# Projection products moved into the expert pairs, expert places given up early, token places permuted

## The edit

The projection of token tile t is done in pair 9 + t, between the turning of the hidden values and the output products, in the two accumulator banks of the other pair; ScalarE and VectorE copy its halves out in the same pair, to expert place t. Places 0 to 4 are not filled again from the 100th tile on, places 17 to 20 from the 144th and 21 to 24 from the 168th, so 20, 16 and then 12 places are refilled. Gate halves 0 to 3 are made in pairs 12 and 13 and the rest in pair 14. 36 filler matmuls stand where the projection was followed by 5. The first tile's expert rows are added with both terms of the first half of the columns before the second. And a token's place within an expert is permuted: the s-th token is put at place 4 (s mod 16) + s div 16 of the first 64, and mirrored in the second 64.

```diff
-    PROJ_SPLIT = 10
+    PROJ_SPLIT, PROJ_FROM, TAIL_FILL = 7, 9, 36
+    LAST_FILL = {**{t: 100 for t in range(TILES)}, **{17 + k: 144 + 24 * (k // 4) for k in range(8)}}
+    GATE_SPLIT = {FIXED - 4: range(0, 2), FIXED - 3: range(2, 4)}
...
+        slot_at = mask[:, 0:P]
...
+        def pj_bank(t):
+            return 2 + 2 * ((PROJ_FROM + t + 1) % 2)
...
+        place, guest_of, landings = {}, {}, {}
+        freed = []
+        for m, n in enumerate(taken):
+            if m < SLOTS_E + EXTRA:
+                place[n], guest_of[n] = m, None
+            else:
+                while m >= LAST_FILL.get(place[taken[freed[0]]], PAIRS * EG):
+                    freed.pop(0)
+                guest_of[n] = freed.pop(0)
+                place[n] = place[taken[guest_of[n]]]
+            landings[n] = 16 * (sum(place[k] == place[n] for k in taken[:m]) + 1)
+            if place[n] < SLOTS_E:
+                freed.append(m)
...
-            if n >= SLOTS_E + EXTRA:
-                sp.wait_ge(used_e, chunk_used(n - SLOTS_E - (EXTRA if n < 2 * SLOTS_E + EXTRA else 0)))
+            if guest_of[n] is not None:
+                sp.wait_ge(used_e, guest_of[n] // 2 + 1)
...
+            def project(i):
+                t = i - PROJ_FROM
+                if not t:
+                    pe.wait_ge(lo_j, 2)
+                pe.wait_ge(ya_e, i)
+                pe.wait_ge(yd_e, i)
+                for half in range(2):
+                    for k in range(2):
+                        for x, w in ((0, 0), (0, 1), (1, 0)):
+                            mm = pe.matmul(acc[0:ROWS[t], pj_bank(t) + half, :], p_half(x, t)[:, k, :],
+                                           (wj_hi, wj_lo)[w][:, k, 512 * half:512 * half + 512],
+                                           start=(k + x + w == 0), stop=(k == 1 and x == 1))
+                    mm.then_inc(pj_done, 1)
...
+                if PROJ_FROM <= i < PROJ_FROM + TILES:
+                    project(i)
...
-            for t in range(TILES):
-                for half in range(2):
-                    if t >= 2:
-                        pe.wait_ge(pj_dve if half else pj_act, t - 1)
...
-            keep_busy(5, 3)
+            keep_busy(TAIL_FILL, 3)
...
+                gate_halves(GATE_SPLIT.get(i, ()))
...
-            gate_halves(range(5, 8))
...
-                                  io128.unsqueeze(1).broadcast_to([P, TILES, P]), ALU.is_equal)
+                                  slot_at.unsqueeze(1).broadcast_to([P, TILES, P]), ALU.is_equal)
...
+                for j, s in ((0, 0), (1, 0), (0, 1), (1, 1)) if not u else ((0, 0), (0, 1), (1, 0), (1, 1)):
...
+            rows = iota[:, 0:SLOTS].rearrange("p (b a) -> p a b", b=4)
+            spread = slot_at[:, :].rearrange("p (c a b) -> p c a b", c=2, b=4)
+            dve.tensor_copy(spread[:, 0, :, :], rows)
+            dve.tensor_scalar(spread[:, 1, :, :], rows, -1.0, float(P - 1), ALU.mult, ALU.add)
```

More of the change, by code:

```diff
@@ L306, in pj @@
         def pj(t):
-            return raw_e[:, t, :] if t < PT else xT[:, :, :].rearrange("p k r -> p (k r)")
+            return raw_e[:, t, :]
+        def pj_bank(t):
+            return 2 + 2 * ((PROJ_FROM + t + 1) % 2)
         def part(at, n):
@@ L519, in trunk @@
             sem("h_turned"), sem("h_hi"), sem("h_lo"), sem("gate_done"), sem("gate_act"), sem("h_final"), sem("st_y"))
+        a14, a15 = EG * (FIXED - 2), EG * (FIXED - 1)
+        taken = [*range(a14), *range(a14, a14 + 8), *range(a15, a15 + 8), *range(a14 + 8, a15), *range(a15 + 8, a15 + EG)]
+        place, guest_of, landings = {}, {}, {}
[11 more added lines that the diff above has]
+                freed.append(m)
         def slot_of(n):
-            return n if n < SLOTS_E + EXTRA else (n - EXTRA) % SLOTS_E
+            return place[n]
         def landed(n):
-            return 16 if n < SLOTS_E + EXTRA else 16 * ((n - EXTRA) // SLOTS_E + 1)
+            return landings[n]
         def tile_in(slot):
@@ L539, in output_used @@
             return i * CHUNKS + CHUNKS + (4 if i == FIXED - 2 else 0)
-        def chunk_used(n):
-            return CHUNKS * (n // EG) + (n % EG) // 2 + 1
         def expert_tile(sp, e, q, slot, landing):
@@ L603, in late_sync @@
                 sp.dma_start(ptok(t)[0:ROWS[t], :], a["p"][t * P:t * P + ROWS[t], :]).then_inc(ld_p, 16)
-            a14, a15 = EG * (FIXED - 2), EG * (FIXED - 1)
-            last_tiles = [*range(a14, a14 + 8), *range(a15, a15 + 8), *range(a14 + 8, a15), *range(a15 + 8, a15 + EG)]
-            for n in [*range(PRELOADED, a14), *last_tiles]:
+            for n in taken[PRELOADED:]:
                 fixed_tile(sp, n)
@@ L712, in finish_pair @@
                     pe.wait_ge(yd_e, i - 1)
+                if PROJ_FROM < i <= PROJ_FROM + TILES:
+                    pe.wait_ge(pj_act, i - PROJ_FROM)
+                    pe.wait_ge(pj_dve, i - PROJ_FROM)
                 outputs(slots_of(i), i % 2, weights_of(i))
+            def project(i):
[11 more added lines that the diff above has]
+                    mm.then_inc(pj_done, 1)
             pe.wait_ge(ld_xg[0], 16)
@@ L763, in late_tensor @@
             more_pairs(pe, n, pair)
-            pe.wait_ge(lo_j, 2)
             pe.wait_ge(ya_e, FIXED)
             pe.wait_ge(yd_e, FIXED)
-            for t in range(TILES):
-                for half in range(2):
-                    if t >= 2:
-                        pe.wait_ge(pj_dve if half else pj_act, t - 1)
[L773 to L778, removed]
             def turn_h(u):
@@ L794, in late_tensor @@
             pe.wait_ge(moe_done, 1)
-            pe.wait_ge(pj_act, TILES)
-            pe.wait_ge(pj_dve, TILES)
             for u in range(TILES):
@@ L859, in late_scalar @@
                 turned_hidden(i)
+                if PROJ_FROM <= i < PROJ_FROM + TILES:
+                    t = i - PROJ_FROM
+                    act.wait_ge(pj_done, 2 * t + 1)
+                    act.activation(pj(t)[0:ROWS[t], 0:512], acc[0:ROWS[t], pj_bank(t), :], ACT.Copy).then_inc(pj_act, 1)
                 if i >= 2:
@@ L870, in late_scalar @@
             turned_hidden(i)
-            gate_halves(range(0, 3))
+            gate_halves(range(4, 6))
             silu(i + 1, hidden_used(i + 1))
-            gate_halves(range(3, 5))
+            gate_halves(range(6, 8))
             act.wait_ge(sent_e[i % 2], 16 * (i // 2))
@@ L892, in late_scalar @@
             more_pairs(act, n, pair)
-            for t in range(TILES):
-                act.wait_ge(pj_done, 2 * t + 1)
-                act.activation(pj(t)[0:ROWS[t], 0:512], acc[0:ROWS[t], 4 * (t % 2), :], ACT.Copy).then_inc(pj_act, 1)
             act.activation(ss_f[0:1, TILES:TILES + 1], neghalf[0:1, 0:1], ACT.Sigmoid)
@@ L1108, in late_vector @@
                 tokens(i + 1)
+                if PROJ_FROM <= i < PROJ_FROM + TILES:
+                    t = i - PROJ_FROM
+                    dve.wait_ge(pj_done, 2 * t + 2)
+                    dve.tensor_copy(pj(t)[0:ROWS[t], 512:D], acc[0:ROWS[t], pj_bank(t) + 1, :]).then_inc(pj_dve, 1)
                 if i >= 2:
@@ L1142, in late_vector @@
             more_pairs(dve, n, pair)
-            for t in range(TILES):
-                dve.wait_ge(pj_done, 2 * t + 2)
-                dve.tensor_copy(pj(t)[0:ROWS[t], 512:D], acc[0:ROWS[t], 4 * (t % 2) + 1, :]).then_inc(pj_dve, 1)
             def add_experts(u):
@@ L1152, in add_experts @@
                 dve.wait_ge(ld_rows[u % 4], 16 + 16 * (u // 4 + 1))
[L1153 to L1159, removed]
+                for j, s in ((0, 0), (1, 0), (0, 1), (1, 1)) if not u else ((0, 0), (0, 1), (1, 0), (1, 1)):
+                    hh = h[0:rows, t, 512 * s:512 * s + 512]
+                    ins = dve.tensor_tensor(hh, hh, ysum[0:rows, u % 4, j, 512 * s:512 * s + 512], ALU.add)
+                    if j:
+                        ins.then_inc(y_added, 1)
+                    elif s or not u:
                         link(ins)
@@ L1175, in gated @@
                     dve.wait_ge(pj_act, TILES)
-                    dve.wait_ge(pj_dve, TILES)
                     for half in range(2):
```

## The program it belongs to

```python
h = h + _hier_moe(_rms(h, g_ffn), ...)      # 32 experts: group of 8 by top-1, two experts in it
    # per expert e:  a, b = split(x @ w_ei[e]);  y += gate[:, e] * ((silu(a) * b) @ w_eo[e])
h = h + sigmoid(_rms(h, g_ple) @ w_ple_gate) * (pe @ w_ple_proj)
```

## Baseline

| | |
|---|---|
| time, median of 3 | 979.54 us (977.26 to 979.7) |
| profiled execution, its own time | 979.22 us |
| its span | 977.4 us |
| TensorE busy | 898.3 us (92%) |
| VectorE, ScalarE, GpSimd busy | 477.0, 359.0, 203.1 us |
| chain that ended last | PE 35%, DMA 15%, DVE 4%, issue 1%, ACT 1% |
| of it | `raw_e<-in_w_ei` 12%, L677 6%, L805 5%, L693 3%, L775 1% |

### Its profile

How to read it: one execution, slowest core, us unless ns; L and a number is a source line. 1 busy time by engine, 2 the same in 40 slices (tenths; PEclk the granted TensorE clock), 3 DMA queues, 4 the chain that set the end, 5 groups by cost and what they waited for, 6 DMA issues and landing times.

```text
span 977.4 us, 13114 instructions
## 1 busy us (share of the span) xinstructions
PE 898.3 (92%) x4571; PEld 616.4 (63%) x4571; DVE 477.0 (49%) x1162; ACT 359.0 (37%) x840; POOL 203.1 (21%) x305
## 2 busy tenths in 40 slices
PE   8999999999999899999879999989997777778998
PEld 8987878787887666645556778863332222223786
DVE  3573473737465589838787646541111112115552
ACT  4533443424243488843346523201111112114321
POOL 1241320404040144485600010010111011100100
PEclk9999999999999999999999999899999999999999
DMA  7434242332221511101412277889999999993511
GB/s 214 141 113 136 65 135 84 116 87 64 86 66 44 186 36 32 31 2 66 162 33 75 51 248 290 289 313 371 418 417 419 418 418 417 417 416 161 194 47 51
DMA packets 80086, 179.10 MB, mean 183 GB/s; under 512 B 16850, under 2 KB 32260, under 8 KB 80020
## 3 DMA queue, kind: packets, MB, share of 16 engines
q1 hardware_dynamic: 71556, 160.27, 45.3%
q0 software_dynamic: 7424, 17.98, 5.0%
q10 hardware_dynamic: 1040, 0.00, 0.1%
HBM read 163.92 MB, written 21.64 MB: 190 GB/s over the span
## 4 chain that ended last, share of the span: by engine, by line
PE 35%; DMA 15%; DVE 4%; issue 1%; ACT 1%; SPq 0%; DVEq 0%; ACTq 0%; POOLq 0%
DMA raw_e<-in_w_ei 12%; PE acc L677 6%; PE acc L805 5%; PE acc L1400 4%; PE acc L1437 4%; PE acc L693 3%; PE acc L1550 2%; PE tp L1383 2%; DMA raw_e<-in_w_eo 2%; PE acc L775 1%; PE acc L1511 1%; PE acc L1613 1%; PE tp L1534 1%; PE tp L666 1%; DMA xg<-hn_rows,src_row 1%
## 5 line engine op out<-in xcount | busy, mean ns | idle before, releaser
L1400 PE MATMUL acc<-whi,lhi 128*128 128x512 f32 (+2 forms) x432 | 168.8, 391 | 3.6 <-DVE wlo L1872 3.5
L1400 PE MATMUL acc<-whi,llo 128*128 128x512 f32 (+2 forms) x432 | 165.8, 384 | 0.0
L1400 PE MATMUL acc<-wlo,lhi 128*128 128x512 f32 (+2 forms) x432 | 165.8, 384 | 0.0
L677 PE MATMUL acc<-raw_e,xT 128*64 128x512 f32 x500 | 119.0, 605 | 29.3 <-DMA raw_e<-in_w_ei 27.8
L677 PEld LDWEIGHTS acc<-raw_e,xT 128*64 128x64 f32 x500 | 36.5, 138 | 107.5 <-issue 105.6
L1656 ACT ACTIVATE whi<-raw,gcol 128x512 fp32r<-128x512 f32 (+2 forms) x96 | 61.7, 690 | 114.8 <-issue 113.1
L1400 PEld LDWEIGHTS acc<-whi,lhi 128*128 128x128 f32 x432 | 81.3, 188 | 21.7 <-DVE wlo L1872 5.8
L1400 PEld LDWEIGHTS acc<-whi,llo 128*128 128x128 f32 x432 | 81.2, 188 | 16.7
L1400 PEld LDWEIGHTS acc<-wlo,lhi 128*128 128x128 f32 x432 | 81.4, 188 | 15.5
L1872 DVE SCALAR_TENSOR_TENSOR wlo<-raw,gcol,whi 128x512 fp32r<-128x512 f32 (+2 forms) x96 | 64.8, 717 | 47.3 <-ACT whi L1656 47.2
L1083 DVE TENSOR_TENSOR gg<-acc,gg 128x256 f32<-128x256 f32 x16 | 6.8, 425 | 133.8 <-ACT gg L828 133.8
(11 more groups left out here) (269 smaller groups left out, 1510.6 us busy)
## 6 DMA issues: line engine op xcount, KB each, us to landing
raw_e<-in_w_ei SPq DMA_DIRECT2D x125, 512.0 KB, 16.0
raw_e<-in_w_eo SPq DMA_DIRECT2D x64, 512.0 KB, 16.4
raw<-in_w_in SPq DMA_DIRECT2D x40, 512.0 KB, 3.5
raw<-in_w_out SPq DMA_DIRECT2D x8, 512.0 KB, 5.9
wp_raw<-in_w_ple_gate SPq DMA_DIRECT2D x8, 512.0 KB, 12.7
raw_e<-y_rows SPq DMA_DIRECT2D x4, 1024.0 KB, 8.6
va_rows<-raw POOLq DMA_DIRECT2D x12, 256.0 KB, 3.1
vh<-va_rows SPq DMA_DIRECT2D x8, 384.0 KB, 3.5
```

What stands on the lines that cost most here:

```text
L677: mm = pe.matmul(acc[rows, 0, :], xT[:, 2 * c + k, rows], tile_in(slots[2 * c + b])[:, 512 * k:512 * k + 512], start=(c == 0 and k == 0), ...
L1400: mm = pe.matmul(bank, x, W[w], start=(kk == 0 and x is hi and w == 0), stop=(kk == c.kt - 1 and x is lo))
```

## Forecast, written ahead of the run

The prediction took the expert pairs to be bound by the DMA engines, at 417 GB/s. Its terms, 3.8 (projection) + 0.5 (order of additions) + 3.5 (permutation) = 7.8 us, gave 971.7 us, range 966 to 976.5.

## Timing with the edit

The kernel now needs 0.69% less time.

The kernel takes 971.75 us (median of 20 runs, 967.51 to 976.59), against 979.12 us before (20 runs, 974.74 to 981.74). The ratio is 0.9931, with a 95% interval from 0.9914 to 0.9947, so 5 to 8 us less. (The ratios here are those on record, not quotients of the two medians.) The profiled execution took 970.18 us, its span is 968.4 us.

A forecast was written before the change was run, and what follows sets the result against it.

The forecast's parts named there:

- The step on the permutation: Expert pairs: permuted token places even out gathers and scatters on the DMA engines, so the last weights land earlier; 3.5 us gained.
- The step on the projection: Behind the last pair: projection moves into slack of pairs 9 to 13, so the first addition starts 3.8 us sooner.
- The strongest case for slower: Expert pairs: with 20, 16, then 12 places DMA runs dry during projections; 9.7 us more, 989 us; chance of slower 0.07.
- The step on the filler: Behind the last pair: 36 filler matmuls last 8.6 us, to about 907, and hold nothing up.
- The step on the order of the additions: Behind the last pair: adding the first half of the columns first starts the transposes one addition sooner, some 0.5 us.

## Review

### Why the time was right, and its parts were not

**The time.** 971.7 us was forecast, with 966 to 976.5; 971.75 us was measured. The sum came out because two errors largely cancelled: between the traces the permutation gave 5.5 us where 3.5 were counted, and the part behind the last pair 1.0 us where 4.3 were counted. That the median came within 0.1 us of the forecast is luck.

**The main cause** is the permutation of the token places. Put alone on the kernel before, it took the time from 978.22 to 973.88 us, and the pairs (first hidden product to the end of the last pair's result) from 242.0 to 237.2 us. Taken out of the changed kernel, it brought the pairs back from 236.5 to 242.0 us and left 976.96 us, where the prediction had 975.2 us without the permutation's part. The pairs take 236.5 to 237.3 us in all six profiles with the permutation and 242.0 us in both without it. What it does is seen in the landings of the weight tiles. Each load reports 16 completions; the last of them came 8.3 us behind the ninth on the last tile before, and comes 2.7 us behind it now, while the ninth itself stayed at 231 us into the stage. Row gathers and scatters move only the places that hold a token. Before, these stood together at the start of each expert's 64 places, and the spread from the first to the last completion grew from 3.8 us at tile 60 to 12.9 us at tile 168. With the tokens dealt out over the places it grew only from 3.4 to 5.5 us at the same tiles.

The Trainium skill has a rule that fits, on the page "DMA: Bandwidth & Descriptors", section "The descriptor swizzle": a transfer to 128 partitions is dealt to the engines four neighbouring partitions at a time, eight engines for the first 64 partitions and eight for the rest. By it, as an estimate, an expert with 36 tokens (the mean of 576 tokens with two experts each over 32 experts) in its first 36 places would give one engine 8 rows and the other seven 4, and the new order 4 or 5 to each. That row gathers and scatters are dealt in this way is assumed. No run here shows which engine was late, so this reason is not shown, and a spread of 5 us remains.

**The step on the permutation.** The prediction read the slow end of the traffic, 354 and then 106 GB/s, as a backlog of some engines, and counted the bytes behind 884 us at full rate: 3.5 us. The backlog was there, whatever its carrier, and the size was too small: the measured gain was 5.5 us in the changed kernel and 4.8 us alone. The end of the backlog was taken to be near 891 us; the last completion of the last weight tile was at 895.1 us in that trace. The windows used ended at 892 us, and bytes per second could not tell when the last share landed. The changed kernel's traffic ends just as slowly (328, then 119 GB/s), although its last share lands 5.5 us sooner: the slow end was a sign of the backlog, but not a measure of it.

**The step on the projection.** Its 14 us left the path behind the last pair, and were forecast to give 3.8 us, because the expert rows then set the start of the additions. That was right: the additions start 10.5 us behind the last result in place of 14.9, 4.5 us sooner. It was also right that the projection is free inside the pairs: without the permutation, the pairs with the projection in them and the places given up take 242.0 us, exactly as before. The strongest case for slower, DMA running dry for want of places, did not come: the traffic stayed at 418 GB/s over the 102 us with the projections.

**The step on the filler** failed. "36 matmuls, 8.6 us, holds nothing up" took a filler call for one matmul. In the trace each call is two: 36 calls are 72 matmuls and 15.78 us. The row that was used was cut off by its window; over a longer one the 5 calls of the kernel before are 10 matmuls:

```profile
912.14 2.32 PE L1492 MATMUL acc<-rope,ident 128*128 128x256 f32 x10
```

The filler ends 2.7 us behind the last of the four additions that the transposes wait for, and the stretch from the first addition to the first gate matmul grew from 4.3 to 7.3 us. With 28 filler calls in place of 36 it is 4.4 us, and the part behind the last result shrinks by 2.1 to 2.6 us, to 76.6 us, at a clock of 1.00. That is 3.5 us under the 80.1 us of before, where 4.3 were forecast. The medians, 969.92 us with 28 calls and 972.79 us with 36, do not part the two beyond their intervals. A filler as short as the forecast 8.6 us would not have been free either: 20 calls last 8.87 us, TensorE then stood idle for 3.04 us, the granted clock fell to 0.50, and the stretch from the first addition to the first gate matmul took 5.5 us in place of 4.4.

**The step on the order of the additions** failed too. It was counted at 0.5 us. With the filler out of the way (28 calls) the stretch from the first addition to the first gate matmul is 4.4 us, against 4.3 us with the old order. The first four transposes (the turning of the first tile, which the gate products need) start sooner, 1.5 us behind the first addition in place of 2.1, but the last four still wait for the fourth addition, and the gate matmuls stand behind these and six more filler matmuls.

**The sum as measured.** 5.5 us in the pairs and 1.0 us behind them are 6.5 us between the two traces, and the measured medians differ by 7.4 us, with an interval of 5 to 8 us. So the parts fit the whole; the 0.9 us between them are less than single executions differ by, and no run puts them down to anything.

### What to carry to other kernels

A DMA share of 1.03 was the same with the completions of a tile 12.9 us apart and with 5.5 us, so the share does not tell whether the work is level. On a stage that DMA bounds, compare the first and the last completion of one tile, and look for row copies that skip some of their rows. Count a filler in the instructions of the trace and not in calls of the program, and set its end to the moment at which the real work is ready: here, in the traces, a filler 2.7 us too long cost 2.1 to 2.6 us, and one 3 us too short gave about 1 us of that back through the clock. When a sum comes out right, check its terms; here the total hid one error of 2 us and another of 3.

### What the runs showed of the hardware

- At an unchanged 417 to 418 GB/s and a share of 1.03, the 16 completions of one 512 KB tile (tile 168) were 12.9 us apart, and with the rows of the gathers and scatters dealt otherwise they were 5.5 us apart.
- Holding tiles back does not level them: with 12 places and the old order of rows the spread of the last tile fell from 9.8 to 6.4 us because the early shares came later (the ninth at 233.3 us into the stage in place of 230.8); the last came at 239.1 us in both.
- After 3.04 us of idle TensorE the granted clock was 0.50 from 908.5 to 911.5 us, 0.77 over the 6 us around it; after 9.8 us of idle it was 0.57 over 14 us, and the first gate matmul then took 990 ns in place of 590. A pause of 0.24 us left it at 1.00.
